# Page numbers, page sums and old window rows at other places, and one page sum of four on ScalarE, in a decode step of two layers

## The chip, the cores and the metric

The kernel runs on one core of a Trainium2 chip. The metric is the device time of one execution in microseconds, the median of several runs. The engines are named as in the profile: TensorE (PE, its weight loads PEld), VectorE (DVE), ScalarE (ACT), GpSimd (POOL) and SyncE (SP). DMAs are issued by the queues of SP, ACT and POOL (SPq, ACTq, POOLq) and carried out by 16 DMA engines.

## What is computed

One inference step of a trunk of two layers, for a prompt of 256 tokens and for 8 samples that decode one token each (264 tokens in all, model width 1024, fp32). Layer 0 mixes with a state-space mixer, layer 1 with sparse attention. Behind each mixer stands the same tail: a layer norm, a mixture of 16 experts of which a router picks two per token, a second layer norm, and a gated input embedding.

```
for i in range(DEPTH):                       # 2
    mix = ssd_mixer(x, ...) if i % 2 == 0 else nsa(x, cache_kv, page_table, cache_win, ...)
    h = layer_norm(ALPHA * x + mix, ...)
    h = layer_norm(ALPHA * h + moe(h, ...), ...)
    x = h + sigmoid(h @ ple_gate) * (p_i @ ple_proj)
```

Two parts of the attention's decode side matter here. The past of each sample, 1024 rows in 8 pages of a pool, is compressed: each block of 64 rows is summed with weights, for keys and values of 4 heads.

```
past_cmp = kv_pool[page_table, :, 0:2].reshape(bsz, PAST_LEN, 2, NSA_KV_HEADS, NSA_HEAD_DIM)
w = softmax(pos_w, axis=1)
kvc = einsum('bnlckd,clk->bnckd', blocks, w)     # blocks of 64 rows
```

And the window cache of 512 rows per sample moves on by one row, so that 511 old rows per sample go to the output as they are: `win_rows[:, t:]`.

## The kernel before

The program is one core's; each stage is a block with one stream of instructions per engine, written out by hand in order, with semaphores between the streams. All engines leave a block before the next one begins. The stages are the state-space mixer, the tail of layer 0, the attention (projections first, then 16 pairs of units with the decode work between them, then the output projection), and the tail of layer 1.

**The tail** (`tail(L)`). SyncE loads expert weights, 2 MB a unit, through 8 places (`load_unit`); unit n takes the place of unit n - 8 when TensorE is done with that. Behind the last of these loads (the two halves of the embedding's gate) SyncE issues, in layer 1, the copy of the old window rows from one array of HBM to another (`win_old`, L1030). It then waits for the last expert, reads one number that decides whether experts have overflowed (L1003), and in layer 0 reads 16 page numbers (`page_number`, L127) and loads the 8 pages of batch 0 (`load_cmp`, L132). On VectorE the second layer norm stands behind the experts: subtract the mean (L1501); in layer 0 multiply batch 0's pages by their weights (`cmp_multiply`, L136, four operations); the reciprocal of the root (L1508); then a loop over 8 tiles of the gate (L1523, L1524, L1514, L1516). In layer 0 four of these tiles are followed by one sum of batch 0 each (`cmp_sum`, L140). The sum of squares is GpSimd's (L1361, L1363), the root ScalarE's (L1330).

**The pages.** A batch is one sample; it has 8 pages, 2 MB, in one of three places (`cmp_buffer`). Its data are four arrays (a = 0 to 3: two of keys, two of values), 128 partitions by 8 pages by 128 rows each. Each array is multiplied by the weights and summed over blocks of 64, which gives 16 sums per partition (`kcd`, called cmp_dec in the profile). VectorE multiplies a = 0 and 1 and sums all four (`compress`), GpSimd multiplies a = 2 and 3. The semaphore `c_used` counts batches summed. Batch b + 3 takes the place of batch b: SyncE loads batches 0, 1, 2, 4, 6, ScalarE's queue batches 3, 5 and 7 (`load_batch`, each with 8 page reads of its own). The places then take keys: SyncE's first three loads of selected keys (`load_kv`, j = 0, 1, 2, 16 DMAs each, L1622) wait for 6, 7 and 8 batches. With 32 page reads between (`read_odd`), j = 3 and the window keys kwin (j = 4 and 5, L1613) follow.

**The projections.** TensorE makes 21 tiles (L1709), 8 products each, in 8 banks of PSUM. ScalarE reads each tile out (L1947, L1949), and behind tiles 3, 7, 11 and 15 issues the load of weights (nsa_w_in, nsa_w_gates) that TensorE needs from tiles 8, 12, 16 and 20 on.

## Time and profile before

| | |
|---|---|
| median of 3 runs | 1119.33 us (1116.6 to 1121.22) |
| profiled execution | 1118.43 us |
| span of the profiled execution | 1116.7 us |
| busy: PE, DVE, ACT, POOL | 1036.7, 494.3, 306.3, 167.8 us |
| mixer, to the start of layer 0's tail | 0 to 290.8 us |
| tail of layer 0 | 290.8 to 596.4 us |
| attention | 596.4 to 815.0 us |
| tail of layer 1 | 815.0 to 1116.7 us |

The span runs from the first to the last instruction. All times below are microseconds from the span's start. The granted clock of TensorE is given as a share of 2.4 GHz: 1.00 is that level, 0.50 the lower one of 1.2 GHz. A releaser behind an arrow is what ended an engine's idle time.

### The profile page before, as it was taken

The page shows a single profiled execution, that of the slowest core. Times are in us where ns is not written, and L with a number is a line of the kernel's source. Part 1 is how long each engine was busy: PE and PEld are TensorE (multiplying, and loading weights), DVE is VectorE, ACT ScalarE, POOL GpSimd, SP SyncE. Part 2 cuts the span into 40 slices and gives each one's busy share as a digit, 9 for nine tenths or more (in the row PEclk, how much of TensorE's full clock was granted, in tenths as well). Part 3 has the DMA queues.
Part 4 walks back from the last instruction along what each step waited for, and adds up shares of the span by engine and source line. Part 5 has one row for each costly group of instructions (what it writes and reads, how often), then busy time and mean ns, then how long its engine had stood idle before and what let it go on. Part 6 is the DMA issues. An engine that isn't in the chain of part 4 may idle for free. (4 is left out here: it accounts for less than half of the span.)

```text
span 1116.7 us, 15016 instructions
## 1 busy us (share of the span) xinstructions
PE 1036.7 (93%) x5267; PEld 639.4 (57%) x5267; DVE 494.3 (44%) x1473; ACT 306.3 (27%) x785; POOL 167.8 (15%) x163
## 2 busy tenths in 40 slices
PE   7999998699999999999896999788999999999987
PEld 5788776488763444444475885344775443444456
DVE  1759798582531111111276996672162111111136
ACT  3111688910321111111132104462051111111124
POOL 0000002420000000000142833553000000000023
PEclk9899999899989999999998998999999999999999
DMA  9645598569429999999774975976984999999974
GB/s 317 220 160 188 154 282 276 197 226 395 189 77 396 427 429 425 428 427 427 297 301 164 394 247 166 326 244 219 428 345 151 403 429 425 428 427 426 429 313 204
DMA packets 89537, 346.33 MB, mean 310 GB/s; under 512 B 14770, under 2 KB 52658, under 8 KB 72402
## 3 DMA queue, kind: packets, MB, share of 16 engines
q1 hardware_dynamic: 82202, 321.94, 74.3%
q10 hardware_dynamic: 5240, 16.03, 3.9%
q0 software_dynamic: 2016, 7.34, 1.7%
q8 instruction: 45, 0.74, 0.3%
q14 instruction: 34, 0.28, 0.1%
HBM read 330.61 MB, written 23.04 MB: 317 GB/s over the span
## 5 line engine op out<-in xcount | busy, mean ns | idle before, releaser
L1460 DVE TENSOR_TENSOR acc<-acc,mo 128x264 f32<-128x264 f32 x64 | 27.5, 429 | 239.0 <-PE mo L1209 238.3
L518 PE MATMUL ss<-xT,expert_ring 128*128 128x264 f32 x384 | 92.9, 404 | 7.1 <-DMA expert_ring<-in_ssd_w_in 7.1
L1199 PE MATMUL mo<-expert_ring,gates_and_hidden 128*64 128x512 f32 x384 | 85.0, 595 | 8.2 <-ACT gates_and_hidden L1306 8.2
L1177 PE MATMUL mh<-expert_ring,x_packed 128*64 128x512 f32 x384 | 91.6, 603 | 0.0
L1158 PE MATMUL mh<-expert_ring,x_packed 128*64 128x512 f32 x384 | 89.1, 618 | 0.4 <-DMA expert_ring<-in_moe_w_gate 0.2
L518 PEld LDWEIGHTS ss<-xT,expert_ring 128*128 128x128 f32 x384 | 75.8, 200 | 21.4 <-issue 7.8
L1709 PE MATMUL na<-xT,expert_ring 128*128 128x264 f32 (+1 forms) x336 | 77.3, 394 | 11.2 <-PEq L1012 11.2
L1347 POOL DMA_INDIRECT x_rows_packed<-x_rows,slot_token_int x14 | 13.5, 961 | 476.6 <-DVE slot_token_int L1428 256.7
L1709 PEld LDWEIGHTS na<-xT,expert_ring 128*128 128x128 f32 (+1 forms) x336 | 64.1, 191 | 24.3 <-issue 11.9
L1469 DVE TENSOR_TENSOR gates_and_hidden<-mh,silu_gate 128x512 f32<-128x512 f32 x16 | 11.1, 691 | 132.8 <-PE mh L1177 132.8
L530 PE MATMUL ss<-xT,expert_ring 128*128 128x264 f32 x256 | 62.9, 400 | 6.3 <-ACT expert_ring_b L409 6.3
L1158 PEld LDWEIGHTS mh<-expert_ring,x_packed 128*64 128x64 f32 x384 | 29.1, 142 | 57.3 <-issue 57.2
L1199 PEld LDWEIGHTS mo<-expert_ring,gates_and_hidden 128*64 128x64 f32 x384 | 26.5, 137 | 59.1 <-issue 48.0
L530 PEld LDWEIGHTS ss<-xT,expert_ring 128*128 128x128 f32 x256 | 48.4, 194 | 19.5 <-ACT expert_ring_b L409 9.8
L1306 ACT ACTIVATE gates_and_hidden<-mo 128x512 f32<-128x512 f32 x16 | 9.6, 597 | 179.9 <-PE mo L1186 179.9
L634 PE MATMUL ss<-conv_out,expert_ring 128*128 128x264 f32 x224 | 51.4, 386 | 0.7 <-issue 0.7
L634 PEld LDWEIGHTS ss<-conv_out,expert_ring 128*128 128x128 f32 x224 | 42.5, 190 | 8.1 <-issue 0.9
L1315 ACT ACTIVATE y_slots<-mo 128x512 f32<-128x512 f32 x32 | 17.4, 594 | 101.3 <-PE mo L1199 101.3
L1209 PE MATMUL mo<-gates_and_hidden,y_slots 128*128 128x264 f32 x128 | 41.5, 406 | 3.9 <-issue 3.9
L1177 PEld LDWEIGHTS mh<-expert_ring,x_packed 128*64 128x64 f32 x384 | 24.0, 136 | 36.3 <-issue 35.5
L1255 PE MATMUL mo<-slot_onehot,expert_ring 128*128 128x266 f32 x192 | 44.4, 387 | 0.0
L136 POOL TENSOR_TENSOR expert_ring<-expert_ring,pos_softmax 128x1024 f32<-128x1024 f32 x14 | 39.0, 2811 | 23.8 <-DMA expert_ring<-in_cmp_pages 23.8
(419 smaller groups left out, 1844.2 us busy)
## 6 DMA issues: line engine op xcount, KB each, us to landing
expert_ring<-in_moe_w_down SPq DMA_DIRECT2D x24, 2048.0 KB, 18.0
expert_ring<-in_moe_w_gate SPq DMA_DIRECT2D x24, 2048.0 KB, 19.0
expert_ring<-in_moe_w_up SPq DMA_DIRECT2D x20, 2048.0 KB, 21.0
expert_ring<-in_ssd_w_in SPq DMA_DIRECT2D x9, 2048.0 KB, 7.9
expert_ring<-in_cmp_pages SPq DMA_DIRECT2D x40, 256.0 KB, 5.5
expert_ring_b<-in_moe_w_gate SPq DMA_DIRECT2D x4, 2048.0 KB, 17.4
expert_ring_c<-in_moe_w_gate SPq DMA_DIRECT2D x4, 2048.0 KB, 21.9
expert_ring<-in_moe_w_up SPq DMA_DIRECT2D x8, 1024.0 KB, 7.3
```

The costliest lines, as they stand in the source:

```text
L136: return eng.tensor_tensor(x, x, wb[:, a:a + 1, :].unsqueeze(1).to_broadcast([P, NPG, 2, BLK]), ALU.mult)
L518: last = mm(pt[m % 4][:, 0:T], wc[:, k, ((m - 1) % 4) * P:((m - 1) % 4 + 1) * P], xT[:, k, :], start=k == 0, stop=k == KD - 1)
L530: last = mm(z_bank[:, 0:T], wc[:, k, (j % 4) * P:(j % 4 + 1) * P], xT[:, k, :], start=k == 0, stop=k == KD - 1)
L634: last = mm(o_bank[m][:, 0:T], w_row(k)[:, m * P:(m + 1) * P], cv[:, k, :], start=k == 0, stop=k == JX - 1)
L1158: last = mm(hb[0][s * CAP:(s + 1) * CAP, :], xg[:, k, s * CAP:(s + 1) * CAP], unit(6 * i + s)[:, k * FF:(k + 1) * FF], start=k == 0, stop= ...
L1177: last = mm(hb[1][s * CAP:(s + 1) * CAP, :], xg[:, k, s * CAP:(s + 1) * CAP], unit(6 * i + 2 + s)[:, k * FF:(k + 1) * FF], start=k == 0, s ...
L1199: last = mm(ob[2 + a][s * CAP:(s + 1) * CAP, :], ht[:, k, s * CAP:(s + 1) * CAP], unit(6 * i + 4 + s)[:, o:o + 512], start=k == 0, stop=k ...
L1209: mm(sc_bank[d % 4][:, 0:T], ys[:, d * P:(d + 1) * P], sgt[:, i, :], start=True, stop=True).then_inc(sc_done, 1)
L1255: last = mm(gate_bank[m % 6][:, 0:T + 2], wc[:, k, (m % 4) * P:(m % 4 + 1) * P], scaled[:, k, :], start=k == 0, stop=k == KD - 1)
L1315: A_(ys[:, a * 512:(a + 1) * 512], ob[2 + a][:], ACT.Copy).then_inc(ys_ok, 1)
L1460: V.tensor_tensor(acc[:, d, :], acc[:, d, :], sc_bank[d % 4][:, 0:T], ALU.add).then_inc(acc_ok, 1)
L1709: last = mm(pb[m % 8][0:M, 0:T], wc[:, k, (m % 4) * P:(m % 4) * P + M], xT[:, k, :], start=k == 0, stop=k == KD - 1)
```

## The change

Four things move. The copy of the old window rows is issued in layer 0, behind the first load of its tail, and no longer in layer 1. The 16 page numbers are read before SyncE's waits for the last expert, and no longer behind them. Batch 0 is no longer summed in the tail: its sums stand at the start of VectorE's stream in the attention's block. And the fourth array (a = 3) of each batch is summed by ScalarE: 16 activations (a copy in place, 128x64) with row accumulation into `kcd` per batch, with the semaphore `c_last` counting them; batch 0 before load 3, batches 1 to 7 ahead of tiles 3, 5, 9, 11, 13, 15 and 18. Every load that waited for `c_used` waits for `c_last` too.

```
+        c_last = sem("c_last")
...
                         load_unit(sp, L, 3 * L, unit(3 * L))
+                        if L == 0:
+                            sp.dma_start(O["win_old"], I["cache_win"][:, 1:, :]).then_inc(win_out, 16)
...
                             load_unit(sp, L, n, unit(n))
-                        if L == 1:
-                            sp.dma_start(O["win_old"], I["cache_win"][:, 1:, :]).then_inc(win_out, 16)
+                        if L == 0:
+                            page = [page_number(sp, n) for n in range(2 * NPG)]
...
                         overflow(sp, over_load)
                         if L == 0:
-                            page = [page_number(sp, n) for n in range(2 * NPG)]
                             load_cmp(sp, 0, page)
...
                                 finish(m - 1)
-                            if L == 0 and 2 <= m < 6:
-                                i1 = cmp_sum(V, 0, m - 2)
-                                if m == 5:
-                                    i1.then_inc(c_used, 1)
...
                     sp.wait_ge(c_used, 2)
+                    sp.wait_ge(c_last, 2)
                     load_cmp(sp, 4, page)
...
                     sp.wait_ge(c_used, 4)
+                    sp.wait_ge(c_last, 4)
                     load_cmp(sp, 6, page)
...
                         sp.wait_ge(c_used, 6 + j)
+                        sp.wait_ge(c_last, 6 + j)
                         load_kv(sp, j, page)
...
+                    def last_sum(b):
+                        if b >= 1:
+                            act.wait_ge(c_mult, 2 * b)
+                        x = cmp_buffer(b)[:, :, 3, :]
+                        for i in range(NBP):
+                            l = x[:, i // 2, i % 2 * BLK:(i % 2 + 1) * BLK]
+                            last = A_(l, l, ACT.Copy, accum_out=kcd[:, 3, b, i:i + 1])
+                        last.then_inc(c_last, 1)
+
                     def load_batch(b):
                         for n in range(b * NPG, (b + 1) * NPG):
                             page[n] = page_number(act, n)
                         act.wait_ge(c_used, b - 2)
+                        act.wait_ge(c_last, b - 2)
                         load_cmp(act, b, page)
+                    last_sum(0)
                     load_batch(3)
+                    sum_at = {3: 1, 5: 2, 9: 3, 11: 4, 13: 5, 15: 6, 18: 7}
                     for m in range(NT):
+                        if m in sum_at:
+                            last_sum(sum_at[m])
                         if m in (5, 12):
...
                         cmp_sum(V, b, 1)
                         dve.wait_ge(c_mult, 2 * b)
-                        cmp_sum(V, b, 2)
-                        cmp_sum(V, b, 3).then_inc(c_used, 1)
-
+                        cmp_sum(V, b, 2).then_inc(c_used, 1)
+
+                    for a in range(3):
+                        i1 = cmp_sum(V, 0, a)
+                    i1.then_inc(c_used, 1)
                     V.memset(kcx[:], 0.0)
...
                             V.tensor_copy(pct[:], pt[5][0:64, 0:SEQ]).then_inc(pct_ok, 1)
+                            dve.wait_ge(c_last, DB)
```

The order of instructions at three places, before and after. First SyncE in layer 0's tail, between the overflow of experts (a loop that is skipped unless there are too many tokens) and the pages; before:

```order
L1036 DMA expert_ring<-in_moe_w_down 128x4096
L1007 REGISTER_ALU
L1007 COMPARE_AND_BRANCH
L1004 UNCONDITIONAL_BRANCH
L127 TENSOR_LOAD page_table
L127 ISA x2
```

and in the changed kernel, behind the last weight loads:

```order
L112 DMA expert_ring_b<-in_moe_w_down 128x4096 [waits m_gate_up]
L112 DMA expert_ring_c<-in_moe_w_down 128x4096 [waits m_gate_up]
L112 DMA expert_ring<-in_ple_gate 128x4096 [waits m_down] x2
L128 TENSOR_LOAD page_table
L128 ISA x2
```

The 16 page reads (each a TENSOR_LOAD and two register instructions) moved from behind the loop to ahead of it and of its waits.

Second VectorE in the loop over gate tiles of layer 0's tail; before, one tile with its sum:

```order
L1523 TENSOR_TENSOR x_packed<-mg,slot_onehot 128x266 [waits e_sig,e_done]
L1524 SCALAR_TENSOR_TENSOR x_packed<-gates_and_hidden,x_packed 128x264 [waits dve_step]
L1514 TENSOR_TENSOR gates_and_hidden<-gates_and_hidden,ple_projected 128x264 [waits e_sig]
L1516 TENSOR_TENSOR xT<-gates_and_hidden,acc 128x264 [waits ln_out,dve_step]
L140 TENSOR_REDUCE cmp_dec<-expert_ring 128x16
```

and the changed kernel, from the last tile into the attention's block:

```order
L1516 TENSOR_TENSOR gates_and_hidden<-gates_and_hidden,ple_projected 128x264 [waits e_sig]
L1518 TENSOR_TENSOR xT<-gates_and_hidden,acc 128x264 [waits ln_out,dve_step]
L1013 UNCONDITIONAL_BRANCH
L2021 UNCONDITIONAL_BRANCH [waits barrier_Pool_Activation_PE_DVE_SP_release]
L141 TENSOR_REDUCE cmp_dec<-expert_ring 128x16 x3
L2037 MEMSET cmp_prompt_pairs 128x16
```

Four sums left the tail, and three stand behind the barrier between the blocks.

Third ScalarE in the attention's projections, from the end of load 3 to the page reads of load 5 (na is the bank of a tile, proj_done TensorE's count of tiles); before:

```order
L132 DMA expert_ring<-in_cmp_pages 128x512
L1947 ACTIVATE expert_ring_b<-na 128x264 [waits proj_done] x4
L99 DMA expert_ring<-in_nsa_w_in 128x4096
L1947 ACTIVATE expert_ring_b<-na 128x264 [waits proj_done]
L127 TENSOR_LOAD page_table
```

and in the changed kernel (the count of GpSimd's multiplications, `c_mult`, has the number of an older semaphore and is printed by its name, s_ld_x):

```order
L133 DMA expert_ring<-in_cmp_pages 128x512
L1962 ACTIVATE expert_ring_b<-na 128x264 [waits proj_done] x3
L1943 ACTIVATE expert_ring,cmp_dec<-expert_ring 128x64 [waits s_ld_x]
L1943 ACTIVATE expert_ring,cmp_dec<-expert_ring 128x64 x15
L1962 ACTIVATE expert_ring_b<-na 128x264 [waits proj_done]
L99 DMA expert_ring<-in_nsa_w_in 128x4096
L1962 ACTIVATE expert_ring_b<-na 128x264 [waits proj_done]
L1943 ACTIVATE expert_ring,cmp_dec<-expert_ring 128x64 [waits s_ld_x]
L1943 ACTIVATE expert_ring,cmp_dec<-expert_ring 128x64 x15
L128 TENSOR_LOAD page_table
```

The sums of batches 1 and 2 stand ahead of tiles 3 and 5, the first of them ahead of the load of weights behind tile 3; another 16 activations stand ahead of load 3.

## Rows read from the trace of the kernel before

**Rows 1.** Timeline, end of layer 0's tail: start, duration, engine, line, operation, count, [idle before <-releaser].
```profile
559.26 5.04 DVE L1501 TENSOR_TENSOR acc<-acc,gates_and_hidden 128x264 f32<-128x264 f32 x8
...
559.82 3.97 SPq L132 DMA_DIRECT2D expert_ring<-in_cmp_pages  x8
...
565.82 0.74 POOL L1363 TENSOR_TENSOR gates_and_hidden<-gates_and_hidden,xT 128x264 f32<-128x264 f32 x1
...
567.36 0.48 ACT L1330 ACTIVATE gates_and_hidden<-mh,eps 128x264 f32<-128x264 f32 x1 [1.29 <-PE mh L1262]
...
569.05 4.63 DVE L136 TENSOR_TENSOR expert_ring<-expert_ring,pos_softmax 128x1024 f32<-128x1024 f32 x4 [4.74 <-DMA expert_ring<-in_cmp_pages]
...
573.72 1.80 DVE L1508 RECIPROCAL slot_onehot<-gates_and_hidden 128x264 f32<-128x264 f32 x1
...
577.94 7.35 PE L1255 MATMUL mo<-slot_onehot,expert_ring 128*128 128x266 f32 x32
...
596.44 18.90 PE L1709 MATMUL na<-xT,expert_ring 128*128 128x264 f32 x74 [11.15 <-PEq L1012]
```

**Rows 2.** Timeline, end of layer 1's tail.
```profile
1103.52 7.35 PE L1255 MATMUL mo<-slot_onehot,expert_ring 128*128 128x266 f32 x32
...
1110.90 0.43 DVE L1523 TENSOR_TENSOR x_packed<-mo,slot_onehot 128x266 f32<-128x266 f32 x1 [1.82 <-PE mo L1255]
...
1113.06 0.43 DVE L1516 TENSOR_TENSOR xT<-gates_and_hidden,acc 128x264 f32<-128x264 f32 x1
```

**Rows 3.** Waits, 596 to 800, of TensorE and SyncE's queue: total us, times, longest.
```profile
PE na L1790 <- DMA expert_ring<-in_kwin: 7.2, 2, 5.1
...
SPq L1622 <- DVE cmp_dec L140: 6.1, 1, 6.1
```

**Rows 4.** Timeline of the attention's projections: ScalarE, VectorE and the queues.
```profile
600.83 4.27 ACTq L132 DMA_DIRECT2D expert_ring<-in_cmp_pages  x8
...
641.63 0.39 ACT L1949 ACTIVATE expert_ring_c<-na 128x264 f32<-128x264 f32 x1 [3.17 <-PE na L1709]
...
645.53 4.60 DVE L140 TENSOR_REDUCE cmp_dec<-expert_ring 128x16 f32<-128x1024 f32 x4
646.79 3.86 ACTq L132 DMA_DIRECT2D expert_ring<-in_cmp_pages  x8
...
650.30 53.81 SPq L1622 DMA_DIRECT2D expert_ring<-in_ksel_pages  x64
...
704.16 1.86 SPq L1613 DMA_DIRECT2D expert_ring<-in_kwin  x4
```

**Rows 5.** Groups by line and form, ScalarE: count | busy us, mean ns | idle before.
```profile
L1984 ACT ACTIVATE cmp_probs<-cmp_probs 128x128 f32<-128x128 f32 x1 | 0.3, 309 | 3.3 <-DVE cmp_probs L2141 3.3
...
L464 ACT ACTIVATE to_end<-to_end 128x64 f32<-128x64 f32 x1 | 0.2, 245 | 0.0
```

**Rows 6.** Timeline, ScalarE in the attention: activations with accumulation, one behind the other.
```profile
675.97 0.40 ACT L1961 ACTIVATE gates_and_hidden<-gates_and_hidden,neg_max 128x128 f32<-128x128 f32 x1 [0.48 <-DVE neg_max L2059]
676.27 0.19 ACT L1961 ACTIVATION_READ_ACCUMULATOR gates_and_hidden<-gates_and_hidden,neg_max 128x1 f32 x1
676.37 0.49 ACT L1962 ACTIVATE gates_and_hidden<-gates_and_hidden,neg_max 128x256 f32<-128x256 f32 x1
```

**Rows 7.** DMA issues by line, the copy of the old window rows: count, KB.
```profile
out_win_old<-in_cache_win SPq DMA_DIRECT2D x1, 8176.0 KB
```

**Rows 8.** Stretches: length, busy us (count) per engine, granted clock, DMA share, GB/s.
```profile
300.00:306.00 6.00, 5.86 (x27) 3.08 (x26) 5.58 (x15) 5.42 (x11) 0.00 (x0) 1.00 0.02 4
...
596.00:600.00 4.00, 3.56 (x8) 2.83 (x9) 3.49 (x6) 0.00 (x0) 3.60 (x2) 0.50 0.02 4
...
1088.00:1094.00 6.00, 5.35 (x24) 4.22 (x23) 2.44 (x4) 3.60 (x6) 3.82 (x5) 1.00 0.49 210
```

**Rows 9.** Timeline, SyncE's queue in layer 0's tail: two loads with nothing between.
```profile
290.77 0.34 SPq L112 DMA_DIRECT2D expert_ring<-in_moe_w_gate  x1
332.12 4.24 SPq L112 DMA_DIRECT2D expert_ring<-in_moe_w_up  x4
```

## Prediction, made before the changed kernel had run

> **What bounds the kernel now.** I read the timeline of the end of layer 0's tail first, then that of the attention block's projections, then the waits of the attention itself, and last the prices. TensorE stands still once for long: its gate matmuls end at 577.94 + 7.35 = 585.29, and its next matmul, the first of the attention block, starts at 596.44 after 11.15 us without work [rows 1]. It waits for the end of the block, which VectorE reaches last: there VectorE waits 4.74 us for the pages of batch 0, multiplies them for 4.63 us, and only then takes the reciprocal (573.72), although the square root was ready at 567.36 + 0.48 = 567.84 [rows 1]. Layer 1's tail has neither pages nor sums, and shows what is left without them: the last gate matmul ends at 1110.87 and VectorE's last addition at 1113.49, 2.6 us later [rows 2].
>
> That is not all that holds the next stage. In the attention TensorE waits 7.2 us for the window keys (kwin) [rows 3]. SyncE issues the 64 loads of selected keys from 650.30 on, one after another with 32 page reads between, for 53.81 us, and the first kwin load follows at 704.16 [rows 4]: a chain that issue alone fills. It starts when the sums of batch 5 are done: VectorE's four sums end at 645.53 + 4.60 = 650.13, and SyncE had waited 6.1 us for them [rows 3, 4]. So what an earlier block start gives reaches the end only as far as batch 5's sums get earlier too; TensorE arriving sooner only waits longer for kwin. This decides the case.
>
> **Page numbers and sums out of the tail.** Loading the pages of batch 0 is issued at 559.82 [rows 1], after 16 page reads that now come before SyncE's waits. Eight reads on ScalarE's queue take about 4.8 us (641.63 + 0.39 to 646.79) [rows 4], so 16 take some 9 us, hidden now under the last experts; the load would be issued near 551 and land near 560 (9.23 us from issue to use, 559.82 to 569.05 [rows 1]). VectorE is free at 559.26 + 5.04 = 564.30, multiplies to 568.93, and takes the reciprocal 4.8 us sooner than now. The four sums (1.15 us each, 4.60 / 4 [rows 4]) leave the loop over eight tiles. Then TensorE's own end bounds the block: 585.29 + 2.6, and 0.3 us for the block's change, gives a start at T0 = 588.2 in place of 596.44, 8.2 us sooner. If only the sums went, and the reciprocal stayed at 573.72, I work out 591.4. Batch 0's three sums on VectorE come back at the start of the block, 3.5 us, beside TensorE's matmuls; they delay batch 1, which is not late, since batch 2 is what VectorE now waits for.
>
> **One of four sums on ScalarE.** Per batch this is 16 activations of 128x64 with an accumulator read each. None stands in the trace. A 128x64 activation without a pointer operand takes 245 ns, a 128x128 one 309 [rows 5]; with a pointer operand and accumulation it is 0.40 us, the read starts 0.30 after it, takes 0.19, and the next starts 0.10 after the read [rows 6]. The added ones are copies without a pointer, so I take 0.245 - 0.10 to the read and 0.10 after it: 0.245 each, 3.9 us a batch. The bounds are 0.15 (the read wholly hidden), 2.4 us a batch, and 0.40 (as in [rows 6]), 6.4 us.
>
> ScalarE's stream is in order, so I add it up from T0, with a page load (8 reads and 8 issues) at 8.7 us (596.44 to 600.83 + 4.27) [rows 1, 4] and a tile each 3.56 us (3.17 + 0.39 [rows 4]); tile 11 is read at T0 + 45.2 (641.63 - 596.44), so tile 4 is there at 20.3, tile 8 at 34.5, tile 10 at 41.6. Sum 0 and load 3 end at 12.6; three tiles and sum 1 at 17.5; tile 3 and its weight load at 18.2; then it waits for tile 4, and sum 2 ends at 24.6, load 5 at 33.3, three tiles and a weight load at 34.6, tile 8 and sum 3 at 38.9, tiles 9 and 10 and sum 4 at 45.9. So tile 11 is read 0.7 late; from its reading to the end of load 7's issue it takes 9.0 us (641.63 to 646.79 + 3.86 [rows 4]); tile 12 and sum 5 end at 59.2. That is 588.2 + 59.2 = 647.4. SyncE starts its chain there in place of 650.30: **2.9 us sooner**. VectorE, with five operations a batch in place of six, is ahead of it. The weights of tiles 8 and 12 are asked for some 2 to 3.5 us later after T0 than now; a stall of that size on TensorE costs nothing, because it reaches the attention about 8 us sooner and then waits for kwin.
>
> New waits: loads 2 apart (3, 5, 7 on ScalarE, 4, 6 on SyncE) and the first key loads wait for ScalarE's sums as well; behind SyncE's wait for batch 1's sum stand load 4, the constants and load 6, which have slack of some 10 us before VectorE needs them. The wait for the last sum before the small keys falls some 20 us after that sum.
>
> **Old window rows.** The copy (8176 KB [rows 7]) leaves the end, where DMA ran at 0.49 and 210 GB/s [rows 8], some 40 us of it, beside work that did not wait for it. It goes behind the load at 290.77 and ahead of the one at 332.12 [rows 9], a stretch in which DMA is nearly idle (0.02 at 300 to 306 [rows 8]). 40 us from about 293 end at 333: nearly all hidden. I take 0 at both ends.
>
> Sum: 1118.4 us of the profiled execution (span 1116.7 and 1.7 around it) less 2.9 gives **1115.5 us**; the median of the runs shown is 0.9 above that execution, so the same change against it is 1116.4, inside the spread of its runs.
>
> **The rivals.** *ScalarE's sums cost 0.40 each.* Then ScalarE never waits: three page loads (26.4), the tiles and weight loads up to sum 5 (4.9) and six sums (38.4) end at T0 + 69.7 = 657.9, 7.6 us later than 650.30, and all of it reaches kwin: 1126.0, slower. It decides from 62.1 - 31.3 = 30.8 us for six sums on, that is 0.32 us for one activation. For it: the nearest rows with an accumulator [rows 6]. Against it: those have a pointer operand, and the row without one is 0.09 shorter at the same size (0.309 to 0.40) [rows 5, 6].
>
> *VectorE and GpSimd get in each other's way.* The multiplication now falls on GpSimd's sum of squares, which ends at 566.56 [rows 1] and releases the square root. Two multiplications (1.16 us each, 4.63 / 4) fall in its last 2.3 us; if each holds GpSimd up for its length, the root and all behind it are 2.3 us later, the reciprocal at 570.1, and T0 by at most 1.2: 1116.7. If the load lands late as well, T0 is 591.4 and the time 1118.7, no gain. The Trainium skill, SBUF — State Buffer, section Who interferes with whom, has this as a rule: a VectorE instruction with two SBUF inputs contends with a GpSimd instruction that reads SBUF.
>
> *TensorE is faster than I take it.* After 11.15 us of idleness the clock stood at 0.50 from 596 to 600 [rows 8], the low one of the two levels, and tile 0 took about 2.5 us longer than a tile (45.2 - 11 x 3.56 = 6.0). After an idle time of 2.9 us it may stay high; tiles and ScalarE's waits then come 2.5 us sooner: 1113.0. With 0.15 for an activation too, some 1111.
>
> *The copy of old rows is in the way.* If it runs no faster beside the first expert loads, the part of it after 332.12 is added to the weights that follow: with 5 us left over at 210 GB/s that is 1 MB, 2.5 us at twice that rate (the share was 0.49), in a stage in which TensorE had not waited for weights: 0 to 2.5 us, 1118.0.
>
> **How the numbers follow.** Chances: my sum, with a few tenths either way, 0.40 (1115.5); clock or cheaper activations 0.27 (1111 to 1113); VectorE and GpSimd, or the late load 0.13 (1116.7 to 1118.7); the copy 0.07 (1118); ScalarE too dear 0.13 (1119 to 1126). The range 1109 to 1122.5 leaves the upper half of the last out, and a few in a hundred below. Half a per cent, about what a measurement of this kernel can tell from no change, is 5.6 us: faster by more 0.25 (the second case with something I didn't see), slower by more 0.11, the rest 0.64.
>
> **What would show it.** TensorE's first projection near 588 with a wait of about 3 us before it; 16 activations of about 0.25 us each and an accumulator read between; SyncE's first key load near 647, waiting for ScalarE; the first kwin load some 3 us before 704; and TensorE's waits for keys grown from some 8 to some 13 us. It is wrong if the first key load follows the block's start by over 62 us, if kwin isn't waited for any more, or if TensorE waits for weights between 332 and 550.

## The result, and the profile after

The changed kernel takes 1131.12 us (median of 4 runs, 1129.93 to 1133.02) against 1118.59 of the kernel before on the same chip: 1.0112 times as long, 95% interval [1.0092, 1.0131]. It is slower by 12.5 us, above the range that I gave. Its profiled span is 1128.2 us, 11.5 more than before.

The loss is made in the first 30 us of layer 0's experts. TensorE's waits from 285 to 600 have a row that the kernel before doesn't have:
```profile
PE mg L1143 <- DMA x_rows_packed<-x_rows,slot_token_int: 12.1, 1, 12.1
```
It waits for the rows that the second group of experts works on. GpSimd gathers them out of an array of HBM (x_rows), to which ScalarE's queue has stored them just before. Timelines of GpSimd and of SyncE's queue:
```profile
344.21 1.12 POOL L1349 DMA_INDIRECT x_rows_packed<-x_rows,slot_token_int  x1 [109.27 <-DVE slot_token_int L1430]
```
```profile
290.27 0.34 SPq L112 DMA_DIRECT2D expert_ring<-in_moe_w_gate  x1
290.65 0.82 SPq L1018 DMA_DIRECT2D out_win_old<-in_cache_win  x1
331.62 4.28 SPq L112 DMA_DIRECT2D expert_ring<-in_moe_w_up  x4
```
The gather is issued at 344.21. With the copy at its old place it is issued at 325.77 (first experiment, below), so it is 18.4 us late. The releaser named in brackets, VectorE, had long been done; the other thing that the gather waits for is the landing of the three stores of x_rows, issued from 308.54 to 311.49. (In the second run below, with the copy alone moved, the profile names the last of these stores as the releaser.) The copy is issued at 290.65. The packets moved from 313 to 318 show what became of the stores (queue: packets, MB, share of 16 engines; q1 is SyncE's queue, q10 ScalarE's):
```profile
q1 hardware_dynamic: 16, 1.05, 48.6%
q10 hardware_dynamic: 16, 0.07, 3.2%
```
Sixteen pieces of the copy, 65,408 bytes each (called 64 KB below), and sixteen of the stores, 4 KB each: they take turns, one for one, so a row of the stores waits for a piece sixteen times its size. From 332 to 344, 96 more packets of ScalarE's queue move, beside the 0.69 MB of the copy that are left by then and the first up weights. By stretches (columns as in [rows 8]) the DMA share with the copy is 0.52 (that this is eight of 16 engines, full, the runs below show). TensorE has nearly nothing to do from 344 to 356, and its granted clock falls: it is 0.65 on average in that stretch and 0.50 in the next:
```profile
297.00:309.00 12.00, 11.85 (x66) 7.99 (x65) 11.23 (x38) 9.51 (x22) 0.00 (x0) 1.00 0.52 220
344.00:356.00 12.00, 0.13 (x1) 0.13 (x2) 0.91 (x6) 0.14 (x1) 2.07 (x2) 0.65 0.99 400
356.00:362.00 6.00, 5.31 (x20) 3.06 (x22) 0.00 (x0) 1.58 (x3) 0.00 (x0) 0.50 0.58 244
362.00:372.00 10.00, 10.00 (x44) 3.22 (x42) 0.00 (x0) 1.09 (x2) 0.00 (x0) 0.86 0.19 56
```
The wait and the stretches at 0.50 and 0.86 together put the rest back by 15.3 us: VectorE's subtraction of the mean starts at 574.57, where it started at 559.26 [rows 1].

From there on the other moves do their work. The end of layer 0's tail, as [rows 1]:
```profile
579.54 6.26 DVE L137 TENSOR_TENSOR expert_ring<-expert_ring,pos_softmax 128x1024 f32<-128x1024 f32 x4
...
581.98 1.60 POOL L1365 TENSOR_TENSOR gates_and_hidden<-gates_and_hidden,xT 128x264 f32<-128x264 f32 x1
...
583.64 0.71 PE L1264 MATMUL mh<-gates_and_hidden,ones 128*128 128x264 f32 x2 [2.39 <-POOL gates_and_hidden L1365]
...
585.83 1.80 DVE L1510 RECIPROCAL slot_onehot<-gates_and_hidden 128x264 f32<-128x264 f32 x1
...
594.97 7.35 PE L1257 MATMUL mo<-slot_onehot,expert_ring 128*128 128x266 f32 x32
...
605.27 0.91 PE L1710 MATMUL na<-xT,expert_ring 128*128 128x264 f32 x3 [2.95 <-PEq L1013]
```
Less the 15.3, the reciprocal is at 570.5 (573.72 before) and the block starts at 590.0 (596.44): TensorE stands still for 2.95 us there and no longer for 11.15. VectorE does not wait for pages any more, but its multiplications take 6.26 us in place of 4.63, and GpSimd's last addition 1.60 in place of 0.74. ScalarE's sums, as [rows 6]:
```profile
605.25 0.26 ACT L1943 ACTIVATE expert_ring<-expert_ring 128x64 f32<-128x64 f32 x1 [0.89 <-PEq L1013]
605.41 0.19 ACT L1943 ACTIVATION_READ_ACCUMULATOR expert_ring<-expert_ring 128x1 f32 x1
605.51 0.24 ACT L1943 ACTIVATE expert_ring<-expert_ring 128x64 f32<-128x64 f32 x1
605.65 0.19 ACT L1943 ACTIVATION_READ_ACCUMULATOR expert_ring<-expert_ring 128x1 f32 x1
605.75 0.24 ACT L1943 ACTIVATE expert_ring<-expert_ring 128x64 f32<-128x64 f32 x1
```
From one to the next it is 0.24 us. SyncE's chain of key loads and the window keys behind it, as [rows 4], and TensorE's waits from 600 to 800, as [rows 3]:
```profile
661.49 54.58 SPq L1620 DMA_DIRECT2D expert_ring<-in_ksel_pages  x64
716.11 1.85 SPq L1611 DMA_DIRECT2D expert_ring<-in_kwin  x4
```
```profile
PE na L1791 <- DMA expert_ring<-in_kwin: 4.7, 1, 4.7
PE na L1764 <- DMA expert_ring<-in_ksel_pages: 4.5, 1, 4.5
```
The chain starts 11.2 us later than before, 4.1 less than the 15.3; the first window keys are asked for 12.0 later; the span is 11.5 longer.

### The profile page after: what moved, and what is told of

It is laid out like the page before. It is cut to its first block and busy times, and to the rows that moved or that the text cites. A ratio compares the mean times of both kernels' runs of the same rounds, so it can differ in the third digit from the quotient of the medians.

```text
span 1128.2 us, 15272 instructions
## 1 busy us (share of the span) xinstructions
PE 1041.1 (92%) x5267; PEld 639.5 (57%) x5267; DVE 494.0 (44%) x1465; ACT 336.0 (30%) x1041; POOL 170.9 (15%) x163
## 5 line engine op out<-in xcount | busy, mean ns | idle before, releaser
L1201 PE MATMUL mo<-expert_ring,gates_and_hidden 128*64 128x512 f32 x384 | 87.7, 611 | 8.2 <-ACT gates_and_hidden L1308 7.6
```

The lines of the kernel that those rows point to most:

```text
L1201: last = mm(ob[2 + a][s * CAP:(s + 1) * CAP, :], ht[:, k, s * CAP:(s + 1) * CAP], unit(6 * i + 4 + s)[:, o:o + 512], start=k == 0, stop=k ...
```

## Experiments

The theory after this reading (A): the copy alone costs some 15 us, since its large pieces hold up the stores that the first gather waits for, and the other moves together gain about 4. The rivals: ScalarE's sums or the contention in the tail lose too (B), or it is the copied bytes that count and not the pieces (C).

**The two halves of the change.** e1 is the change without its first move; e2 is the kernel before with that move alone. The edit of e1:
```
-                        if L == 0:          # behind load_unit(sp, L, 3 * L, ...)
-                            sp.dma_start(O["win_old"], I["cache_win"][:, 1:, :]).then_inc(win_out, 16)
...
+                        if L == 1:          # behind the last load of the experts, as before
+                            sp.dma_start(O["win_old"], I["cache_win"][:, 1:, :]).then_inc(win_out, 16)
```


> The whole change, except that the copy of the old window rows is issued where the kernel before issues it, at the end of layer 1's expert loads. Theory A (the copy in layer 0 is the whole loss, through the stores of x rows that the first row gather waits for; the other moves gain about 4 us): the gather is issued near 326 again and not at 344, TensorE has no wait for it, the attention block starts near 590, and the time is 1114 to 1116, ratio 0.996 to 0.998. Rival B (ScalarE's sums or the contention in the tail lose as well, and the copy is only a part of the loss): 1120 or more. The chain of SyncE's key loads starts near 646 by A (661.49 in the changed kernel less 15.3).

> The kernel before with one edit: the copy of the old window rows issued right after the first expert load of layer 0. Theory A: the row gather is issued some 18 us later than 326, TensorE waits some 12 us for it, and the time is that of the kernel before plus about 15 us, 1133 to 1135, some 3 us above the changed kernel. Rival B: the copy alone costs less than 8 us, 1126 or less, and the rest of the loss belongs to the sums.

e1: 1116.09 us, ratio to before 0.9976 [0.9959, 0.9993]. e2: 1133.28 us, 1.0124 [1.0108, 1.0139]. e1's gather, TensorE's block start, and SyncE's chain:
```profile
325.77 1.12 POOL L1349 DMA_INDIRECT x_rows_packed<-x_rows,slot_token_int  x1 [90.90 <-DVE slot_token_int L1430]
```
```profile
589.27 3.18 PE L1710 MATMUL na<-xT,expert_ring 128*128 128x264 f32 x8 [2.96 <-PEq L1013]
```
```profile
647.20 54.21 SPq L1620 DMA_DIRECT2D expert_ring<-in_ksel_pages  x64
701.46 1.85 SPq L1611 DMA_DIRECT2D expert_ring<-in_kwin  x4
```
and e2's wait of TensorE, and its gather, with its releaser:
```profile
PE mg L1141 <- DMA x_rows_packed<-x_rows,slot_token_int: 11.1, 1, 11.1
```
```profile
344.55 1.11 POOL L1347 DMA_INDIRECT x_rows_packed<-x_rows,slot_token_int  x1 [108.76 <-DMA x_rows<-y_slots]
```
By the ratios, the copy's move costs 1.24% and the rest gains 0.24%; within their intervals the two give the change. So B, as a source of this loss, falls: the copy alone makes it. (That ScalarE's sums, taken alone, lose 0.28% shows further below.) e1's time is at the upper edge of what A had (1114 to 1116, ratio 0.996 to 0.998).

**Is it the pieces?** e3 cuts the copy at its new place into 4 KB pieces, e4 issues it as it is, but only when the stores have landed.
```
 e3: dst, src = [x.rearrange("b (c r) n -> b c (r n)", r=7) for x in (O["win_old"], I["cache_win"][:, 1:, :])]
     for c0 in range(0, 3584, 1024):
         c1 = min(c0 + 1024, 3584)
         sp.dma_start(dst[:, :, c0:c1], src[:, :, c0:c1]).then_inc(win_out, 16)
 e4: sp.wait_ge(r_rows, 48)          # ahead of the copy
```


> The changed kernel with the copy in the same place, but cut into four DMAs by columns, so that its pieces are 4 KB (the last 2 KB) in place of 64 KB. The same bytes move at the same time. Theory A (on a DMA engine that the copy uses, each 4 KB piece of the stores of x rows waits its turn behind one 64 KB piece of the copy: 16 pieces of either queue were moved in each 5 us from 313 to 328): the stores end within 5 to 8 us of their issue, the gather is issued near 326 and TensorE's wait for it is below 2 us; 1114 to 1119. Rival C (the bytes are what counts: the stores wait until the copy is through, whatever its pieces): the gather is still some 18 us late, and the time 1129 to 1133.

> The changed kernel with one wait more: SyncE issues the copy of old rows only when the stores of x rows have landed, near 313, in 64 KB pieces as in the change. Theory A (a queue with small pieces is held up by turns with the 64 KB pieces, whichever queue it is): the gather is issued on time near 326, but the gather itself (8 pieces of 4 KB on each DMA engine) and the first up weights (8 pieces on each) now take their turns with the copy: they land some 10 to 20 us after their issue in place of 5 to 7, and TensorE waits for them; 1118 to 1128. Rival D (only the stores are hurt, since a read from the page of rows and the weights are spread over other DMA engines): no wait on TensorE, and 1114 to 1117.

e3: 1122.73 us, 1.0029 [1.0011, 1.0046]; the gather is issued at 325.73. e4: 1141.08 us, 1.0181 [1.0159, 1.0203]. TensorE's waits from 285 to 600 in e3, and in e4:
```profile
PE mh L1163 <- DMA expert_ring<-in_moe_w_gate: 5.0, 2, 2.7
```
```profile
PE mg L1144 <- DMA x_rows_packed<-x_rows,slot_token_int: 10.5, 1, 10.5
...
PE mh L1161 <- DMA expert_ring<-in_moe_w_gate: 4.5, 2, 2.3
```
Small pieces let the stores through, as A has it, and the wait for the gather is gone, though the same bytes move: C falls. But both kernels show a second cost, a wait for gate weights that the change itself doesn't have, and both came out above what I expected, e4 by 13 us. The bytes that SyncE's queue moved from 286 to 332, less the 2.18 MB of the gate load (e1's figure), tell how much of the copy's 8.37 MB was left when the up weights were asked for: 0.69 MB in the change, 1.87 in e3, 4.36 in e4. From there on the weights fill the DMA engines (share 0.99 to 1.02 from 344 to 372 in e1), so what is left of the copy delays them. In e4 the gather, issued at 326.57, also takes its turns with the copy.

**Half of it, and none of it.** e6 is e3 with four of the eight batches (`[0:DB // 2]`), the others at the old place. e5 is e1 with no copy; the old window rows aren't written.

> As e3 (copy in layer 0 in 4 KB pieces), but only the first four of the eight batches are copied there; the other four stay at the end of layer 1's expert loads. In e3, 6.5 of 8.4 MB were through before the up weights were asked for at 332 and 1.9 MB were not; TensorE then waited 6.1 us for gate weights. Theory A (what is left of the copy at 332 comes on top of a weight stream that already fills the DMA engines): half a copy is through by about 315, no wait for gate weights, and the time is e1's, 1115 to 1117.5. Rival F (it is the stores or the small pieces themselves that cost the 6.6 us): 1119 or more.

> As e1 (the change with the copy of old rows at its former place), but without that copy at all: the old window rows aren't written. It prices the copy's former place. Theory A (the copy at the end runs beside work that doesn't wait for it, so moving it away from there had nothing to give): the same as e1 within a us, 1115 to 1117. Rival E (the copy costs something at the end too, which the move could have saved): 1113 or less.

e5: 1115.0 us, 0.9959 [0.994, 0.9978]. That is 1 to 2 us below e1, with intervals that overlap: a cost of the copy at its old place isn't shown, and its move had little or nothing to gain. e6: 1122.87 us, 1.0022 [1.0001, 1.0043], as slow as e3. I had missed something. Half a copy in e6:
```profile
297.00:309.00 12.00, 11.86 (x63) 8.05 (x62) 11.31 (x38) 9.90 (x23) 0.00 (x0) 1.00 0.28 112
```
and a whole one in e3:
```profile
297.00:309.00 12.00, 11.86 (x67) 7.99 (x66) 11.21 (x38) 9.50 (x22) 0.00 (x0) 1.00 0.52 211
```
Half the rate at half the share: e6's copy goes over half as many DMA engines, and each of them has as much to do as in e3. At 332 it has 0.87 MB left on four engines where e3 has 1.87 on eight, and TensorE waits 5.2 us for gate weights. That gave a new theory (G): what counts is when the last engine is through with its share, and a copy goes over no more engines than its first dimension can be cut into. That dimension is the batches, eight in the change and in e3 and four in e6 (the text for e9 below counts rows, 584 and 292, which gives the same 8 and 4). The Trainium skill has this as a rule (DMA: Bandwidth & Descriptors, section Why a DMA increments its semaphore by 16 and not by 1): a DMA is spread over the largest number of engines, up to 16, that divides the slowest dimension of both of its sides. The shares of 0.52 and 0.28 agree with 8 and 4.

**The same copy over 16 engines.** e9 and e13 in pieces of 4 KB, e10 in the 64 KB pieces of the change; in all three the first dimension is 16, and the place is the change's.
```
 all: dst, src = [x.rearrange("b r n -> b (r n)").rearrange("b (c n) -> c b n", c=16) for x in (O["win_old"], I["cache_win"][:, 1:, :])]
 e9:  for k in range(16): sp.dma_start(dst[:, :, k * 1022:(k + 1) * 1022], src[:, :, k * 1022:(k + 1) * 1022]).then_inc(win_out, 16)
 e10: sp.dma_start(dst, src).then_inc(win_out, 16)
 e13: as e9, cut at multiples of 1024 (the last 992)
```


> The changed kernel, with the copy at its new place in 16 DMAs whose first dimension is 16 (pieces of 4 KB). The run with half a copy gave 106 GB/s at a DMA share of 0.26, the runs with a whole copy 212 at 0.52: an engine of the 16 moved about 26 GB/s in each, so the copies went over 8 and 4 engines, as many as the first dimension of 584 or 292 rows can be cut into (584 is 8 times 73, 292 is 4 times 73), and half a copy took as long as a whole one. Theory G (what counts is when the last engine is through with its part of the copy): over 16 engines the copy moves at about 420 GB/s, and with the stores of x rows it is through at about 319, ahead of the gather (326) and the up weights (331.5); TensorE waits neither for the gather nor for gate weights, and the time is e1's, 1115 to 1117.5. Rival F (small pieces, or the stores among them, cost some 6 us by themselves): 1119 or more.

> The changed kernel, with the copy at its new place as one DMA of the same 64 KB pieces, but with 16 as its first dimension in place of 8. Theory G (when the last engine is through): the copy moves at about 420 GB/s and ends near 319; the stores of x rows still take turns with 64 KB pieces until then, but the gather is issued on time at 326, and the time is e1's, 1115 to 1117.5. Rival H (the 64 KB pieces by themselves hold the stores for as long as in the change): the gather is issued near 344 again, 1129 to 1133.

> As e9 (the copy of old rows in layer 0, 16 DMAs, first dimension 16), but cut at multiples of 4096 bytes in place of 4088 within each 65,408-byte stretch. In e9 the DMA engines were full (share 1.10 from 297 to 309) and moved only 223 GB/s, where the 64 KB pieces of e10 moved 388 at a share of 1.03 and the 4096-byte pieces of e3 212 at 0.52. Theory G1 (e9's pieces begin at odd multiples of 8 bytes and are cut up, 49 of 452 packets under 512 bytes; that, and not their size, doubled their time): some 400 GB/s from 297 to 309, the copy and the stores through before 326, the time is that of e1 and e10, 1114 to 1117.5. Rival F (pieces of 4 KB from and to device memory don't go faster than some 220 GB/s over any number of engines): the share is 1 again at some 220 GB/s, TensorE waits for the gather, and the time is 1125 or more.

e10: 1114.83 us, 0.997 [0.9954, 0.9985]. e9: 1131.16 us, 1.0116 [1.01, 1.0133]. e13: 1115.2 us, 0.9973 [0.9953, 0.9992]. The stretch from 297 to 309 in e9, in e10 and in e13:
```profile
297.00:309.00 12.00, 11.85 (x66) 7.97 (x65) 11.24 (x38) 9.52 (x21) 0.00 (x0) 1.00 1.10 223
```
```profile
297.00:309.00 12.00, 11.86 (x59) 7.99 (x60) 11.41 (x36) 9.90 (x24) 0.00 (x0) 1.00 1.03 388
```
```profile
297.00:309.00 12.00, 11.86 (x66) 7.98 (x65) 11.24 (x38) 9.51 (x21) 0.00 (x0) 1.00 0.99 345
```
In e10 the copy leaves the engines early enough that the gather starts on time (its first gate load is issued at 291.60, 1.4 us later than in e1, and so is the gather), although the stores take turns with 64 KB pieces there too (32 pieces of each from 314 to 322):
```profile
327.12 1.25 POOL L1350 DMA_INDIRECT x_rows_packed<-x_rows,slot_token_int  x1 [90.85 <-DVE slot_token_int L1431]
```
G stands: the copy at its new place costs nothing that can be told from e1 once it goes over all engines, in 64 KB pieces or in those of 4096 bytes; both kernels' intervals overlap e1's. e9 missed since its pieces of 4088 bytes take twice the time of e13's (below), so that the copy was not through in time: TensorE waited 6.7 us for the gather and 6.1 for gate weights. Rival F falls with e13, rival H with e10.

**The rest of the change, apart.** e8 has only the page reads and batch 0's sums at their new places, all sums on VectorE; e14 has only the sums on ScalarE (last_sum, c_last and its waits).

> The kernel before with the page reads ahead of the overflow waits and the sums of batch 0 at the start of the attention block, all four sums of each batch on VectorE; no sums on ScalarE, copy at its former place. Theory P: the block starts near 589.3 as in e1 (11.5 TensorE wait down to 3), VectorE has 1.16 us more for each batch, and the sums of batch 5, with those of batch 0 in the same stretch, release the key loads at 646 to 649; the time is within 1.5 us of e1, 1114.5 to 1117.5. Rival R (ScalarE's sums are what makes the gain of e1): the chain starts at 650 or later and the time is that of the kernel before, 1118 to 1120. Rival S (ScalarE's sums hold the chain back, since SyncE in e1 waits for ScalarE's sum of batch 5): the chain starts before 645 and the time is 1113 or less.

> The kernel before with only the fourth sum of each batch on ScalarE; the three other sums of batch 0 stay in the tail's loop, the page reads and the copy where they were. Theory P (SyncE's key loads start when ScalarE has its sum of batch 5, some 57.5 us after the block's start in e1 and in the changed kernel): the block starts about one sum (1.15 us) sooner, near 595.3, the chain of key loads at 652.5 to 653.5 in place of 650.3, and the time is 2 to 3 us above the kernel before, 1120 to 1122. Rival R (the sums on ScalarE relieve VectorE and start the chain sooner): 1117 or less.

e8: 1114.27 us, 0.9952 [0.9933, 0.9971]. e14: 1121.86 us, 1.0028 [1.0004, 1.0053]. SyncE's chain in e8, and in e14:
```profile
645.58 53.85 SPq L1619 DMA_DIRECT2D expert_ring<-in_ksel_pages  x64
699.47 1.85 SPq L1610 DMA_DIRECT2D expert_ring<-in_kwin  x4
```
```profile
651.04 54.21 SPq L1623 DMA_DIRECT2D expert_ring<-in_ksel_pages  x64
705.30 1.97 SPq L1614 DMA_DIRECT2D expert_ring<-in_kwin  x4
```
The reads gain 0.48%, ScalarE's sums lose 0.28%; the sum of the two is about e1's 0.24%. In e1 SyncE's longest wait ahead of the chain is for ScalarE (L1653, 7.6 us); in e8 VectorE alone releases it, 1.6 us sooner. From the start of the attention's block to the chain it is 57.93 us in e1 and 57.94 in e14, and 53.86 in the kernel before and 54.24 in e8: ScalarE's sums start the chain some 4 us later. In e14's profile only 0.7 us of this is seen, since there the subtraction of the mean, ahead of all that e14 moves, starts 2.8 us sooner than before (556.46), for a reason that isn't known, and the block 3.3 us sooner (593.10, where I had expected 595.3). Both chains start somewhat sooner than I expected (646 and 652.5), and e8's time lies just below what I had for it. Rival R falls in both; rival S has the direction right, but not the size.

**Is TensorE pinned to SyncE's chain?** 24 of SyncE's page reads in this block go ahead of waits in which it stands still: in e7 on e1, in e11 on e8, in e12 on the kernel before.
```
                     read_pages(6)
+                    read_pages(0)
                     sp.wait_ge(c_used, 4)
...
-                    read_pages(0)
...
+                    read_odd(0)
                     for j in range(3):
-                        if j == 1:
-                            read_odd(0)
```


> As e1, with 24 of SyncE's page reads in the attention block moved ahead of the waits in front of them: the eight of batch 0 ahead of load 6's wait, and 16 of the odd batches from between the first and the second set of selected keys to ahead of the first set's wait, where SyncE stands still for some 12 us. Theory P (as in the prediction: TensorE is pinned to SyncE's chain of key loads, which issue alone fills): the chain starts at 647 as in e1 and takes some 45 us in place of 54.2, the first window keys are asked for near 692 in place of 701.5, TensorE's waits of 5.3 us for selected keys and 4.2 us for window keys fall to 2 us or less together, and the time falls by 5 to 9 us, 1107 to 1111. Rival Q (the keys' transfer or the sums of batches 6 and 7 hold the chain, or the same wait comes back at the value loads): the chain stretches or the waits move, and the time is within 2 us of e1, 1114 to 1118.

> e8 (page reads and sums of batch 0 moved, all sums on VectorE, copy at its former place) with the 24 page reads of the attention block moved as in e7. Theory P (TensorE is pinned to SyncE's chain of key loads, and ScalarE's sums only move its start): the chain starts near 645.5 as in e8, it takes some 48 to 50 us as in e7 (it waits for the sums of batches 6 and 7), the first window keys are asked for near 694 to 697, and the time is 1106 to 1110, at least as early as e7 (1109.4). Rival R (ScalarE's sums pay once the reads are out of the chain): 1111 or more.

> The kernel before, with only the 24 page reads of the attention block moved as in e7; nothing of the change. Theory P: the chain starts at 650.3 as before and takes some 48 to 50 us in place of 53.8; TensorE's wait of 7.2 us for window keys shrinks by 4 to 5, and the time falls by 4 to 5 us, 1113.5 to 1115.5: as much as the change without its copy gave (2.5 us), or more, without any of it. Rival Q (the wait comes back at a later load, or the chain stretches): 1117 or more.

e7: 1109.4 us, 0.9903 [0.9872, 0.9933]. e11: 1106.04 us, 0.9898 [0.988, 0.9915]. e12: 1112.96 us, 0.9957 [0.9944, 0.997]. The chain in e7, in e11 and in e12:
```profile
647.60 49.75 SPq L1620 DMA_DIRECT2D expert_ring<-in_ksel_pages  x64
697.39 1.85 SPq L1611 DMA_DIRECT2D expert_ring<-in_kwin  x4
```
```profile
646.40 46.40 SPq L1619 DMA_DIRECT2D expert_ring<-in_ksel_pages  x64
692.85 1.85 SPq L1610 DMA_DIRECT2D expert_ring<-in_kwin  x4
```
```profile
651.97 49.00 SPq L1622 DMA_DIRECT2D expert_ring<-in_ksel_pages  x64
701.01 2.47 SPq L1613 DMA_DIRECT2D expert_ring<-in_kwin  x4
```
Two of the three shorten the chain otherwise than I expected. e7's takes 49.75 us in place of some 45, since SyncE now waits inside it for sums of later batches (3.2 us for ScalarE, 2.4 for VectorE), as rival Q has it in part, and TensorE's wait for window keys stays at 3.5 us; e11's takes 46.40 us, less than the 48 to 50 I had, with 1.8 us of such waits. e12's time lies just below its range (its profiled execution, at 1116.81 us, lies above its median). In these kernels the profiled span follows the issue of the first window keys (differences to the kernel before, 704.16 and 1116.7):

| kernel | first kwin issue | difference | span | difference |
|---|---|---|---|---|
| after | 716.11 | +12.0 | 1128.2 | +11.5 |
| e14 | 705.30 | +1.1 | 1118.7 | +2.0 |
| e1 | 701.46 | -2.7 | 1112.6 | -4.1 |
| e12 | 701.01 | -3.2 | 1115.0 | -1.7 |
| e8 | 699.47 | -4.7 | 1109.6 | -7.1 |
| e7 | 697.39 | -6.8 | 1109.4 | -7.3 |
| e11 | 692.85 | -11.3 | 1103.8 | -12.9 |

They agree within 2.4 us over a range of 24. The row of the changed kernel shows nothing of the chain, as all that stands behind the copy is late there; the rows of e12, e7 and e11 do, against the kernel before, e1 and e8, from which they differ by the page reads alone: the window keys are asked for 3.2, 4.1 and 6.6 us sooner, and the spans are 1.7, 3.2 and 5.8 us shorter. TensorE still waits 3.9 us for the window keys in e11. e11 takes 1.0% less than the kernel before; its ratio can't be told from e7's, so these two don't show what ScalarE's sums cost once the reads are out of the chain.

## Why the prediction was wrong, step by step

- **Old window rows (the step that failed).** I put 40 us of copy into "a stretch in which DMA is nearly idle" and took 0 at both ends. At the old end no cost is shown (e5, 1 to 2 us below e1 and within the noise). At the new one it is 15 us (e1 and e2). I read one stretch of 6 us, 300 to 306 [rows 8], and the two loads of SyncE's queue around it [rows 9], but not the other queues: from 308.54 on ScalarE's stores the rows that GpSimd gathers at 326 and TensorE reads at 344. Nor did I ask what the share of 0.49 in [rows 8] meant; it was eight engines working all the time, and so the 40 us, and with them the harm. Over 16 engines the step would have held (e10, e13). None of my three signs of being wrong stood in the trace: the first key load follows the block's start by 56.2 us, kwin is waited for, and TensorE waits for no weights between 332 and 550. It waits for rows, which I hadn't listed.
- **The copy as a rival.** I had it at 0 to 2.5 us, through weights asked for after 332. That cost exists, and is larger where more is left of the copy (5 to 7 us of gate waits in e3, e4 and e6). In the change itself no such wait appears; the stores are what counts.
- **Page numbers and sums out of the tail.** Mechanism right, size off: 588.2 was forecast, 590.0 came (less 15.3; e1 589.27, with all before it 0.7 us sooner). The mis-sized term is the multiplication beside GpSimd's squares, 6.26 us in place of 4.63, and with it TensorE's wait for GpSimd, 2.39 us in place of 0.7. That is what the rival on VectorE and GpSimd described, a little above its bound of 1.2 us. ScalarE's stream is counted from the block's start, so this delay went into the start of the chain.
- **ScalarE's sums.** 0.245 forecast, 0.24 measured; the dear rival (0.40) is out. As my sum had it, ScalarE, and not VectorE, now releases the keys. But without these sums the chain starts sooner (e8). I counted the sum of parts, and didn't ask what each would give alone: e14 against the kernel before, and e1 against e8, put this one at some 3 us of loss (the intervals of e1 and e8 overlap, that of e14 is just clear of no change).
- **The chain and what hangs on it.** Forecast 647.4 and 2.9 us of gain; e1 has 647.20, 2.7 us by its kwin issue and by its ratio. That this is so near is luck: the block started 1.1 us later than I had it, and ScalarE took 57.93 us from there in place of 59.2. That TensorE is pinned to the chain is shown by the three kernels that do nothing but shorten it (e12, e7 and e11).
- **TensorE's waits for keys.** Forecast some 13 us; 9.2 in the change, 9.5 in e1. The block started later than I had it, and TensorE waits longer for VectorE on its way there (neg_max 4.5 us in e1, 2.7 before).
- **The clock.** In the changed kernel it stayed at 1.00 from 604.9 to 609, after 2.95 us without work; in e1, after 2.96, it was 0.59 from 589.3 to 593. The chain starts 56.22 us behind the block's start in the changed kernel, and 57.93 to 57.99 in the ten other kernels with ScalarE's sums, in all of which the clock was at 0.50 for some 3.4 us of the block's first 5. So the rival of a faster TensorE came true in the changed kernel alone, with 1.7 us of its 2.5. What decides between the two isn't settled.

## What to carry to other kernels

Before a large transfer goes into a stretch that looks idle, list every small transfer of every queue that falls into it, and who waits for that; then work out when its last engine is through, from the share as well as from the rate. The copy ran beside work that didn't wait for it, and moving it had no gain to show. Where a chain of issues on one queue sets the end, take its register reads out of it first: here that gave 0.43% on the kernel before, where the change without its copy gave 0.24%.

## What the runs showed of the hardware

- **Queues take turns piece by piece.** From 313 to 332 of the changed kernel 61 copy pieces of 64 KB and 62 store pieces of 4 KB were moved, one for one to within one in each stretch of 4 or 5 us. A copy piece took some 2.4 us (48.6% of 16 engines for 5 us, by 16 pieces). The Trainium skill (DMA: Bandwidth & Descriptors, section Queues, rings and completion order) says that an engine drains a whole packet, typically of 9 to 17 descriptors, from one queue before it turns to the next. By that, as an estimate from this figure of the Trainium skill, a store would have waited once for 9 to 17 pieces of the copy, some 22 to 41 us, and its queue's pieces would then have gone together. Here the turn was one piece of either queue, and the measurement decides.
- **The number of engines a copy uses shows in the DMA share**: 0.28 at 112 GB/s, 0.52 at 211 and 1.03 at 388 for first dimensions of 4, 8 and 16 (e6, e3, e10).
- **Pieces that begin at multiples of 4088 bytes took twice as long** as those that begin at multiples of 4096 within the same stretches. From 300 to 309, 452 packets at a share of 1.106 in e9 are 0.35 us each, 805 at 0.978 in e13 are 0.17. That pieces were cut up, as I had guessed from the small packets, is not borne out: e13 has the same part of them (88 of 807 under 512 bytes, 49 of 454 in e9). The two differ in where the pieces begin and, by 8 bytes, in their size; which of these doubles the time, and why, wasn't tried.
- **VectorE and GpSimd slow each other.** GpSimd's last addition of squares took 1.60 us beside VectorE's multiplications and 0.74 without, and the four multiplications 6.26 and 4.63. Of these four, the three that overlap additions took 1.76 us each, and the fourth 1.21, as all four did before. Each of the three ended some 1.1 us after the addition that was running when it began, and each of the last two additions 0.60 us after the multiplication that was running then: this looks like taking turns by whole operations, not like sharing.
